# Rotary halves exchanged by shifted ScalarE copies, with another order at the heads' begin and shorter chains at the stage ends

**Profiler page.** How to read it: one execution, slowest core, us unless ns; L and a number is a source line. 1 busy time by engine, 2 the same in 40 slices (tenths; PEclk the granted TensorE clock), 3 DMA queues, 4 the chain that set the end, 5 groups by cost and what they waited for, 6 DMA issues and landing times.

```text
span 3630.0 us, 50014 instructions
## 1 busy us (share of the span) xinstructions
PE 3456.6 (95%) x16784; PEld 2693.9 (74%) x16784; DVE 2491.3 (69%) x3685; ACT 1824.6 (50%) x2860; POOL 378.8 (10%) x371
## 2 busy tenths in 40 slices
PE   7999999998999999999989998999999999999997
PEld 5766778786766778787768866888888576678885
DVE  5577487826577477835656546999999446579995
ACT  3466422323366432324542235788888346368884
POOL 0010010001000010001024300111111000011110
PEclk9999999999999999999999999999999999999998
DMA  4211222222211222222210007999999221099994
GB/s 148 76 44 45 87 81 97 89 97 70 87 42 42 88 75 99 87 99 85 85 41 1 7 18 257 358 365 367 354 377 387 88 73 36 23 334 372 390 380 165
DMA packets 161082, 546.08 MB, mean 150 GB/s; under 512 B 28192, under 2 KB 28192, under 8 KB 159776
## 3 DMA queue, kind: packets, MB, share of 16 engines
q1 hardware_dynamic: 141408, 510.37, 38.6%
q0 software_dynamic: 16256, 16.84, 1.4%
q10 hardware_dynamic: 3264, 16.78, 1.2%
HBM read 547.02 MB, written 38.80 MB: 161 GB/s over the span
## 4 chain that ended last, share of the span: by engine, by line
PE 87%; DVE 6%; ACT 4%; issue 1%; DMA 1%; ACTq 0%; POOL 0%; SPq 0%; DVEq 0%; POOLq 0%
PE psum L719 24%; PE psum L721 23%; PE psum L720 22%; PE psum L1022 3%; PE psum L868 2%; PE psum L901 2%; PE psum L1198 1%; PE psum L883 1%; PE psum L782 1%; PE psum L754 1%; DVE arena L1989 1%; PE psum L1204 1%; DMA arena<-rows_out_m 1%; PE psum L1305 1%; DVE arena L2002 1%
## 5 line engine op out<-in xcount | busy, mean ns | idle before, releaser
L2616 DVE TENSOR_TENSOR ew_r<-arena,ehigh_r 128x1024 fp32r<-128x1024 f32 x648 | 750.2, 1220 | 19.7 <-ACT ehigh_r L1819 16.9
L1961 DVE TENSOR_TENSOR ring_rounded<-ring,highs 128x1024 fp32r<-128x1024 f32 x292 | 358.7, 1229 | 503.1 <-ACT highs L1380 503.1
L1380 ACT ACTIVATE highs<-ring 128x1024 fp32r<-128x1024 f32 x292 | 308.5, 1058 | 760.5 <-PE psum L721 754.9
L1819 ACT ACTIVATE ehigh_r<-arena 128x1024 fp32r<-128x1024 f32 x648 | 632.0, 1053 | 28.6 <-DMA arena<-in_moe_w 15.9
L719 PE MATMUL psum<-oab_r,highs 128*128 128x512 f32 x1360 | 567.0, 417 | 13.2 <-DVE arena L2087 6.2
L721 PE MATMUL psum<-oab_r,ring_rounded 128*128 128x512 f32 x1424 | 565.5, 397 | 0.0
L720 PE MATMUL psum<-h_r,highs 128*128 128x512 f32 x1232 | 486.8, 395 | 0.0
L719 PE MATMUL psum<-ehigh_r,xT_high_r 128*128 128x512 f32 x864 | 350.2, 405 | 7.7 <-DVE xT_low_r L2620 6.3
L721 PE MATMUL psum<-ehigh_r,xT_low_r 128*128 128x512 f32 x864 | 339.3, 393 | 0.0
L720 PE MATMUL psum<-ew_r,xT_high_r 128*128 128x512 f32 x864 | 337.6, 391 | 0.0
L719 PEld LDWEIGHTS psum<-oab_r,highs 128*128 128x128 f32 x1360 | 257.2, 189 | 104.7 <-issue 37.6
(11 more groups left out here) (362 smaller groups left out, 6251.2 us busy)
## 6 DMA issues: line engine op xcount, KB each, us to landing
arena<-in_moe_w SPq DMA_DIRECT2D x648, 512.0 KB, 5.8
ring<-in_wstream SPq DMA_DIRECT2D x312, 512.0 KB, 3.3
rows_in_m<-arena ACTq DMA_DIRECT2D x4, 2048.0 KB, 9.6
arena<-rows_out_m ACTq DMA_DIRECT2D x8, 1024.0 KB, 7.8
x<-in_xT SPq DMA_DIRECT2D x8, 256.0 KB, 6.8
result<-x SPq DMA_DIRECT2D x8, 256.0 KB, 2.1
const<-in_const SPq DMA_DIRECT2D x1, 1112.5 KB, 9.3
arena<-rows_in_m,arena POOLq DMA_INDIRECT x58, 6.6
```

What stands on the lines that cost most here:

```text
L1380: act.activation(highs[:, r % HIGHS, :], ring[:, r, :], ACT.Copy) \
L1819: act.activation(ehigh_r[p], ew[:, p, :], ACT.Copy).then_inc(expert_cast[mi], 1)
L1961: dve.tensor_tensor(ring_r[:, c % R, :], ring[:, c % R, :], high.bitcast(F32), ALU.subtract).then_inc(weights_split, seq.step(ch="split"))
L2616: TT(ew_r[p], ew[:, p, :], ehigh_r[p].bitcast(F32), ALU.subtract).then_inc(expert_split[mi], 1)
```

**Timings so far.**

| what | before |
|---|---|
| median of 3 runs | 3633.78 us (3628.09 to 3636.5) |
| the profiled execution | 3631.85 us, span 3630.0 us |
| PE busy | 3456.6 us (95%), 16784 products |
| DVE busy | 2491.3 us (69%) |
| ACT busy | 1824.6 us (50%) |
| chain that ended last | PE 87%, DVE 6%, ACT 4% |

**Reference program.**

```python
def apply_rope(x, positions):
    ...
    x1, x2 = xf[..., :half], xf[..., half:]
    return jnp.concatenate([x1 * cos - x2 * sin, x2 * cos + x1 * sin], axis=-1)

def hybrid_layer(x, ...):
    h = rms_norm(x, attn_pre_gain)
    u = h @ w_in                      # queries, keys, values, gates
    ...
    o_a = swa_sink_attention(qa, ka, va, attn_sinks)          # on rotated qa, ka
    o_b = nsa_attention(qb_raw, qb_rot, kc, vc, ks, vs, kw, vw, gates)
    mixed = jax.nn.sigmoid(g_a) * (o_a @ w_branch_a) + jax.nn.sigmoid(g_b) * (o_b @ w_branch_b)
    x = x + rms_norm(mixed @ w_out, attn_post_gain)
    h = rms_norm(x, ffn_pre_gain)
    x = x + rms_norm(conv_ffn(h, ffn_w_up, ffn_conv_w, ffn_conv_b, ffn_w_down), ffn_post_gain)
```

**Patch.** In the projections, four ScalarE copies of 32 partitions each, two with a scale of -1, write the exchanged halves of a tile to an SBUF buffer (two of them in turn) where a TensorE product by the permutation stood; VectorE multiplies there by the sine. At the heads' begin the scores of the first two pairs are issued ahead of the last token-major step; the token-major products go to banks 4 to 7, the compression to banks 1 and 2, and the gates' sigmoid is made of an exponential on ScalarE and an addition and reciprocal on VectorE. The waits for whole stages are split by bank or tile at the branch and output projections, with the last pair's tiles last. The sums of squares ahead of two norms leave their last two or three tiles to products on TensorE. In the up projection VectorE takes the next tile out of PSUM before it convolves the present one. In the first stage one weight split stands ahead of the angles.

```diff
+            def sums_in_parts(stage, acc, src, apart, bank=7):
+
+                for n, k in enumerate(apart[:-1]):
+                    pe.wait_ge(act_done, seq.at(f"{stage}.sq{k}"))
+                    pe.matmul(psum[:, bank, :], ones, src[:, k, :], start=(n == 0), stop=False)
+                pe.wait_ge(dve_done, seq.at(f"{stage}.acc"))
+                pe.matmul(psum[:, bank, :], ones, acc, start=False, stop=False)
+                pe.wait_ge(act_done, seq.at(f"{stage}.sq{apart[-1]}"))
+                pe.matmul(psum[:, bank, :], ones, src[:, apart[-1], :], start=False, stop=True) \
+                    .then_inc(pe_done, seq.step(f"{stage}.ss"))
...
-                def turn_pair(i):
-                    if i >= 2:
-                        pe.wait_ge(dve_done, seq.at(f"rope{i - 2}"))
-                    pe.wait_ge(dve_done, seq.at(f"fm.d{TURNS[i][0]}"))
-                    pe.matmul(psum[:, 6 + i % 2, :], perm, fm[:, TURNS[i][0], :], start=True, stop=True) \
-                        .then_inc(pe_done, seq.step(f"turn{i}"))
-
                 for r in range(4, NFM):
                     tile("fm", r, both, drained=dve_done)
-                    turn_pair(r - 4)
...
                 def cmp_out(s):
+                    if s == 2:
+                        scores(0)
+                        scores(1)
...
-                token_major("tm", both, TM_COLS, between=cmp_out)
...
-                pe.wait_ge(dve_done, seq.at(f"rope{len(TURNS) - 1}"))
-                scores(0)
-                scores(1)
+                pe.wait_ge(act_done, seq.at("n1.col"))
+                token_major("tm", both, TM_COLS, banks=(4, 5, 6, 7), between=cmp_out)
...
-                meet("branch")
...
-                added_sums("n2", total)
-                idle_products(5, 5)
+                sums_in_parts("n2", total, oab8, (6, 7))
+                idle_products(7, 5)
...
-                added_sums("n4", total)
+                sums_in_parts("n4", total, sq, (4, 5, 6))
...
+                def turned(i):
+
+                    tile_in, dst = TURNS[i][0], turn_tmp[:, i % 2, :]
+                    act.wait_ge(dve_done, seq.at(f"fm.d{tile_in}"))
+                    if i >= 2:
+                        act.wait_ge(dve_done, seq.at(f"rope{i - 2}"))
+                    for q in range(4):
+                        to, other = slice(32 * q, 32 * q + 32), slice(32 * (q ^ 1), 32 * (q ^ 1) + 32)
+                        act.activation(dst[to], fm[other, tile_in, :], ACT.Copy, scale=1.0 if q % 2 else -1.0) \
+                            .then_inc(act_done, seq.step(f"turn{i}"))
+
                 for r in range(2, NFM):
...
                     cast_weights(S_LAYER[1] if r >= NFM - 2 else 0)
+                    if r >= 4:
+                        turned(r - 4)
...
+                turned(9)
+                turned(10)
...
-                act.wait_ge(slot_used, seq.at("tm.s3"))
-                for t in range(NT):
...
-                    act.activation(gate[:, t, :], psum[:, t, GATE_C:TM_COLS], ACT.Sigmoid, scale=token_rs[:, t:t + 1]) \
...
                 exps(0)
+                exps(1)
+                act.wait_ge(slot_used, seq.at("tm.s3"))
+                for t in (3, 0, 1, 2):
...
+                    act.activation(gate[:, t, :], psum[:, 4 + t, GATE_C:TM_COLS], ACT.Exp, scale=minus_token_rs[:, t:t + 1]) \
+                        .then_inc(act_done, seq.step(f"tm.e{t}"))
...
-                        dve.wait_ge(pe_done, seq.at(f"turn{i}"))
-                        dve.tensor_tensor(turn_tmp, psum[:, 6 + i % 2, :], sinT, ALU.mult).then_inc(dve_done, seq.step())
+                        dve.wait_ge(act_done, seq.at(f"turn{i}"))
+                        t = turn_tmp[:, i % 2, :]
+                        dve.tensor_tensor(t, t, sinT, ALU.mult).then_inc(dve_done, seq.step())
...
-                    dve.wait_ge(slot_used, seq.at(f"up.t{r}"))
-                    dve.tensor_tensor(u[:, 2:T + 2], psum[:, r % 4, :], rs, ALU.mult).then_inc(dve_done, seq.step(f"up.d{r}"))
-                    dve.wait_ge(dve_done, seq.so_far())
+                    if r + 1 < 2 * PAIRS:
+                        up_out(r + 1)
+                    dve.wait_ge(dve_done, seq.at(f"up.d{r}"))
```

More of the change, by code:

```diff
@@ L300, in build @@
         cj = take(8, 4)
-        token_rs = take(8)[:, 0:NT]
+        token_rs, minus_token_rs = (take(8)[:, 0:NT] for _ in range(2))
         tmp = take(6, T)
         total = tmp[:, 4]
-        turn_tmp = tmp[:, 2]
+        turn_tmp = tmp[:, 2:4]
         pbuf = tmp[:, 0:4]
@@ L452, in build @@
         KEYS = {"A": 0, "slc": 1, "win": 2}
+        LAST_PAIR_LAST = (0, 1, 2, 4, 5, 6, 3, 7)
         NU = 8 * NT
@@ L801, in _ @@
                 mm.then_inc(pe_done, seq.step("n1.cols"))
-                def turn_pair(i):
-                    if i >= 2:
-                        pe.wait_ge(dve_done, seq.at(f"rope{i - 2}"))
-                    pe.wait_ge(dve_done, seq.at(f"fm.d{TURNS[i][0]}"))
-                    pe.matmul(psum[:, 6 + i % 2, :], perm, fm[:, TURNS[i][0], :], start=True, stop=True) \
-                        .then_inc(pe_done, seq.step(f"turn{i}"))
                 for r in range(4, NFM):
                     tile("fm", r, both, drained=dve_done)
-                    turn_pair(r - 4)
-                pe.wait_ge(act_done, seq.at("n1.col"))
                 for kv in range(2):
+                    pe.wait_ge(dve_done, seq.at(f"fm.d{9 + kv}"))
                     pe.wait_ge(dve_done, seq.at(f"cmp.b{kv}"))
@@ L820, in _ @@
                             two = 8 * s + i
-                            mm = pe.matmul(psum[:, 4 + kv, 0:2 * NC], w[:, i, :],
+                            mm = pe.matmul(psum[:, 1 + kv, 0:2 * NC], w[:, i, :],
                                            blocks[kv][:, two, :, :].rearrange("p g c -> p (g c)"),
@@ L824, in _ @@
                         mm.then_inc(slot_used, seq.step(f"cmp.u{kv}" if s else None, ch="slot"))
-                turn_pair(9)
-                turn_pair(10)
                 def cmp_out(s):
+                    if s == 2:
+                        scores(0)
+                        scores(1)
                     if s:
@@ L834, in cmp_out @@
                         w2v = sm("w2v")[:, g * P:(g + 1) * P]
-                        pe.matmul(psum[:, 4, g * NC:(g + 1) * NC], w2k, hid[:, 0, g * NC:(g + 1) * NC],
+                        pe.matmul(psum[:, 1, g * NC:(g + 1) * NC], w2k, hid[:, 0, g * NC:(g + 1) * NC],
                                   start=True, stop=True)
-                        mm = pe.matmul(psum[0:NC, 5, g * P:(g + 1) * P], hid[:, 1, g * NC:(g + 1) * NC],
+                        mm = pe.matmul(psum[0:NC, 2, g * P:(g + 1) * P], hid[:, 1, g * NC:(g + 1) * NC],
                                        w2v, start=True, stop=True)
                     mm.then_inc(pe_done, seq.step("cmp.kv"))
-                pe.wait_ge(dve_done, seq.at(f"fm.d{NFM - 1}"))
-                token_major("tm", both, TM_COLS, between=cmp_out)
                 gate_weights = []
@@ L848, in gate_step @@
                     if k == 0:
-                        if n:
-                            pe.wait_ge(act_done, seq.at(f"gates.d{n - 1}"))
+                        pe.wait_ge(act_done, seq.at(f"gates.d{n - 1}" if n else "tm.e3"))
                         gate_weights[:] = [v.rearrange("p (k c) -> p k c", c=P) for v in weights()]
@@ L861, in scores @@
                     else:
-                        pe.wait_ge(act_done, seq.at("tm.out"))
+                        pe.wait_ge(dve_done, seq.at(f"rope{len(TURNS) - 1}"))
+                        pe.wait_ge(act_done, seq.at("cmp.out"))
                     for g in range(2):
@@ L873, in turn @@
                     pe.wait_ge(dve_done, seq.at(f"h{p}.p"))
-                    if p:
-                        pe.wait_ge(act_done, seq.at(f"h{p - 1}.t"))
+                    pe.wait_ge(act_done, seq.at(f"h{p - 1}.t" if p else "tm.e1"))
                     for g in range(2):
@@ L890, in weigh @@
                     pe.wait_ge(act_done, seq.at(f"h{p}.t"))
-                    if kind == "A" and p:
-                        pe.wait_ge(act_done, seq.at(f"out{p // 4 - 1}"))
+                    if kind == "A":
+                        pe.wait_ge(act_done, seq.at(f"out{p // 4 - 1}" if p else "tm.e2"))
                     n = 1 if kind == "cmp" else len(kts)
@@ L923, in _ @@
                     w = [v.rearrange("p (k c) -> p k c", c=P) for v in weights()]
[L924 to L929, removed]
+                    for n in LAST_PAIR_LAST:
+                        br, k = n // 4, n % 4
+                        if r == 0:
+                            pe.wait_ge(dve_done, seq.at(f"oab.lo{n}"))
+                        mm = product(psum[:, (a, b)[br], :], [v[:, n, :] for v in w],
+                                     [oab8_r[:, n, :], outs_r[:, br, k, :]], k == 0, k == 3)
                     mm.then_inc(slot_used, seq.step(f"branch.t{r}", ch="slot"))
```

(96 more changed lines are left out.)

**Forecast.** TensorE was taken to bound both layers; 10.1 (exchanges) + 8 (heads' begin) + 2 (up projection) + 2.5 (sums) + 2 (branch) = 24.6 us a layer, 49 us for two, from 3633.8 to about 3585 us, between 3566 and 3607.

**After the run.** The kernel now needs 1.6% less time.

| what | after |
|---|---|
| median | 3574.38 us (3571.94 to 3575.32, 4 runs); before, beside it, 3635.14 us |
| ratio | 0.9835, 95% interval 0.9818 to 0.9852 |
| profiled execution | 3571.94 us, span 3570.1 us |
| PE busy | 3430.0 us (96%), 16768 products |
| DVE, ACT busy | 2476.9 us (69%), 1878.0 us (53%) |

The kernel is faster by 60.8 us (1.65%; the interval of the ratio leaves out 1); 49 us were forecast.

What follows compares the result with a forecast made beforehand.

Steps and rivals of the forecast that it cites:

- the sign: Whole kernel: faster, with a chance of 0.94, against 0.03 within 0.2% and 0.03 slower.
- the leading mechanism: Input projections: exchanges of halves leave TensorE for ScalarE copies; the 11 of a layer save 10.1 us.
- The step of the forecast that read the price from a period: Input projections: 6.40 us a tile against 5.48 us without a rotary product, so one exchange costs TensorE 0.92 us.
- The copies fit: Projections: four ScalarE copies take 2.4 us, with the cast 3.5 us of a 5.5 us tile; ScalarE and VectorE keep up.
- The forecast's way to the slow side: Projections: copies waiting for VectorE's rope hold up weight casts, 8.0 us a tile, 29 us added; near 3650 us; slower 0.03.
- The heads' begin: Heads' begin: first scores ahead of the last token-major step and no second table load save 8 us a layer.
- 5 us of the waits as removed: Heads' begin: of TensorE's 4.3 us and 3.4 us waits, 5 us a layer go.
- The up projection's trim: Up projection: its 3.7 us wait loses 2 us a layer.
- The sums of squares: Ahead of the column sums: the 7.0 us wait loses 2.5 us a layer, net of the added products.
- the smaller trims: Branch: smaller trims save 2 us a layer.

**Why the prediction was right, and where its terms were off.**

The forecast was 3585 us; measured were 3574.38 us, inside the range, with the sign and the leading mechanism right. The gain was 60.8 us instead of 49 us. That the sum came so near is partly luck: two terms were set too high, by some 8 to 10 us at the heads' begin and 4 us in the up projection, and a missing term of 12 us or more and a sum of squares set too low made up for them.

**The main cause: 22 fp32 products left TensorE's in-order stream.** The forecast read the price from the period of the weight casts, 6.40 us a tile against 5.48 us for a tile without the product, and put 20 us on it for two layers. Moving the exchange alone in the kernel before took 25.3 us off; putting the products back in the changed kernel cost 22.9 us. By the traces the two layers differ by 23.6 and 18.9 us. The period fell to 5.52 us in both kernels with copies. So this is the largest part of the gain, some 40% of it by the medians, and it adds to the rest almost unchanged. The step of the forecast that read the price from a period held: a product leaves two overlapping records of 0.60 us each, and neither one nor both of them is the price. What the period does not show is a wait of 1.4 us ahead of one of these products in each layer, which went with them. Both stand in the row of the products in the kernel before, 54 to 107 us (17 of 18 records are in the trace):

```profile
L807 PE MATMUL psum<-arena,const 128*128 128x512 f32 x17 | 8.8, 596 | 1.4 <-DVE arena L2087 1.4
```

**The copies fit, as forecast.** Four copies were put at 2.4 us; they take 2.60 us a tile, 0.63 us each, and 1.06 us of cast and 1.84 us of idle make up the rest of 5.52 us. A 32-partition copy of 512 columns costs as much as a 128-partition activation of 512 columns (630 and 634 ns in the mean), so the four pieces of a tile cost four times a whole tile. The Trainium skill's page "ScalarE: Activation LUTs", section "What ACT_TABLE_LOAD costs", gives an ACTIVATE with immediate scale and bias as 186 ns plus 0.833 ns an element of a partition, an estimate of 0.61 us here; the trace agrees within 4% (0.630 and 0.634 us). The forecast's way to the slow side, copies that wait for VectorE and hold up casts, did not occur: a copy waited for VectorE once between two casts, 0.99 us, and each of the nine casts between 44 and 90 us still waits for TensorE, 0.87 us at the least, not for a copy.

**The term that was missing: some 12 us from one read that was moved.** The forecast had nothing at the begin of the projections. There the change also moved ScalarE's read of the token-wise scale columns behind two casts. In the kernel before, ScalarE waits for a TensorE product that stands behind a whole tile; the casts behind it come late; VectorE, in order, waits for a cast ahead of its first eviction; and TensorE waits 3.1 us for a free bank at its fifth tile. With this read alone put back, the kernel took 3589.39 us, 15.0 us more, with that wait of 3.1 us back in both layers, and 6.6 and 5.7 us more in the projection stages of the two layers. In the trace another 2.9 us lie in the heads of the two layers, at a lower granted clock but with no other wait; that the read causes them is not shown. In the first layer a second wait went, 2.8 us for a weight split that VectorE did behind the angles; no kernel undid that alone.

**A slow clock adds to the wait.** With the read put back, TensorE stands 3.1 us. Behind the wait its products come 0.43 us apart, up to 49.2 us in the first layer and 854.7 us in the second, and then 0.23 us as in the changed kernel. The granted clock over 6 us at the end of the wait is 0.70 and 0.50 in the two layers, where the changed kernel has 1.00; 0.50 is the lower of its two levels, 1.2 of 2.4 GHz. With 3.1 us of wait, 3.5 of the 6.6 us and 2.6 of the 5.7 us are left for the slow clock.

```profile
43.66 0.63 PE L721 MATMUL psum<-h_r,highs 128*128 128x512 f32 x1
44.08 0.63 PE L722 MATMUL psum<-oab_r,ring_rounded 128*128 128x512 f32 x1
...
49.70 0.40 PE L721 MATMUL psum<-h_r,highs 128*128 128x512 f32 x1
49.94 0.39 PE L722 MATMUL psum<-oab_r,ring_rounded 128*128 128x512 f32 x1
```

The Trainium skill's page "TensorE: Matmul & The Clock Gate", section "Part 1: The HAM clock gate (the "warmup" mystery)", says that "the default state is throttled, and activity releases the throttle"; by that rule, the wait costs more than its length, and the trace agrees here (6.6 and 5.7 us for 3.1 us).

**The heads' begin was oversized.** The forecast put 8 us a layer there, 5 of waits and 3 of slow clock. By the two traces the stretch up to the first gate product lost 8.5 us a layer, but the first scores moved 1.4 us into the token-major stage, and the heads grew by 3.3 to 3.6 us, with new waits of 2.0, 1.1, 0.4 and 0.4 us for VectorE and ScalarE: 3.5 to 3.9 us net. Some 1.5 us of the heads' growth is a slow clock, not a wait, and moves from run to run (last section). Putting the order alone back cost 6.1 us for both layers by the medians, whose intervals overlap, and 3.7 us a layer by the stages. The step that failed is "5 us of the waits as removed": it counted the waits that go and not those that the emptied queue meets next.

**The up projection's trim gave nothing.** Of the 3.7 us wait ahead of the down projection, 2 us a layer were counted as gained. The wait fell to 0.9 us, and 2.7 us of a new one, for a weight split behind VectorE's low parts, came 11 us later. The traces show it; no kernel undid this part alone.

**The sums of squares were undersized.** Net 2.5 us a layer were forecast, with the added products as a cost. With both sums put back the kernel took 3586.95 us, 12.6 us more, but its runs reach from 3576.6 to 3590.14 us and the intervals overlap; by the traces the two layers are 9.7 us longer, 3.8 and 3.7 us of it at the output projections alone. No cost of the added products shows: they stand where TensorE waited 4.4 and 2.7 us, and the granted clock is 1.00 behind them. With the sums back but TensorE kept busy by idle products the kernel took 3579.89 us. How much is the chain and how much the clock is settled by stage only: 2.9 of 3.8 us are chain at the first layer's output projection, and most of 2.0 us is clock at its down projection.

Put together, the four parts undone one by one cost 22.9 + 15.0 + 6.1 + 12.6 = 56.6 us of 60.8 us by the medians. By the traces, from the first product to the first one behind the second layer, it is 18.9 + 14.6 + 6.3 + 9.7 = 49.5 us of 58.0 us. What is left holds the 2.8 us of the first layer and the branch stage, 1.5 us a layer shorter by the traces (the forecast had 2 us for the smaller trims there); neither was tried alone.

**What to carry to other kernels.**

Price an operation in a bounding engine's in-order stream by the period of what repeats around it, with and without; here 0.88 us a tile was right, where two overlapping records of 0.60 us each were not the price. Follow each moved line to the engine that waits for it: one read of four columns, moved behind two casts, was worth some 12 us through two other queues. Count a removed wait as gained only up to the next one that the same engines will meet, and look for slow clock behind every wait of TensorE. Compare the stages of the traces before a few us between two medians are called a price.

**What was not expected of the hardware.**

The same wait does not always cost the clock. In the changed kernel TensorE waits 2.65 us in the first layer and 2.66 us in the second at the same place in the down projection; the first stretch of 22 us is granted 1.00, the second 0.92, and 22 x 0.08 = 1.8 us is about what the second layer's down stage is longer than the same stage with the heads' order put back (128.7 against 127.0 us).

```profile
679.00:701.00 22.00, 18.82 (x80) 15.04 (x81) 15.71 (x23) 10.71 (x16) 0.00 (x0) 1.00 0.22 72
...
1478.00:1500.00 22.00, 18.70 (x73) 14.84 (x74) 15.58 (x23) 10.71 (x16) 0.00 (x0) 0.92 0.21 71
```

The heads show it more plainly. With the exchange put back to TensorE products, the first layer has the same waits at the heads' begin as the full change (2.0, 1.1, 0.4 and 0.4 us) and the same wait of 2.1 us ahead of the branch products. The clock falls behind the first waits in the full change (0.98 and 0.91), and behind the last one with the products back (0.87): the heads of the latter are 1.5 us shorter and its branch stage 1.6 us longer. What decides this, no run here shows. First the full change, then the kernel with the products back:

```profile
117.40:130.00 12.60, 9.08 (x47) 5.46 (x48) 8.30 (x27) 6.68 (x23) 0.00 (x0) 0.98 0.12 42
130.00:145.00 15.00, 15.00 (x91) 9.59 (x91) 10.60 (x36) 9.15 (x30) 1.27 (x1) 0.91 0.12 37
324.00:337.00 13.00, 10.87 (x71) 8.91 (x71) 9.16 (x13) 12.47 (x18) 1.27 (x1) 1.00 0.25 79
...
128.60:141.20 12.60, 9.09 (x49) 5.38 (x50) 8.32 (x27) 6.67 (x23) 0.00 (x0) 1.00 0.13 42
141.20:156.20 15.00, 15.00 (x96) 9.57 (x95) 11.25 (x38) 10.56 (x34) 2.55 (x2) 1.00 0.17 54
335.00:348.00 13.00, 10.87 (x53) 8.65 (x50) 8.88 (x13) 11.11 (x16) 1.12 (x1) 0.87 0.22 75
```
